# The norm between mixing and FFN: its sum of squares is built from totals gathered during the output projection, and one pass forms the FFN's input

## The diff under test

During the projection, ScalarE now squares each of the tiles 0 to 6 out of PSUM (into a ring of four buffers, `m_squares`) before it copies it, and VectorE gathers three totals over the tiles: `m_sq` (squares), `m_gained` (squares by g*g) and `m_cross` (mix * x * g). That is four VectorE instructions a tile. The last tile is not added to the totals: its square and its product with x go to TensorE by themselves. TensorE sums the totals and the last tile over partitions for three rows, and adds the mean of x*x from sums that were kept since the first norm (`x_kept`). VectorE makes the second norm's variance from these rows with the first root. After that one pass over the tiles does everything: the normed term, the add into x, the scaling for the FFN and the rest `lo`. The squares of x on ScalarE, the second round of `sums` with its idle matmuls and the idle matmuls ahead of the first spread are gone. `tiles_behind` multiplies three FFN tiles along with the pass, the third two steps behind, and `last_rows(0, 1)` moves into its third step. Chunk 2 is split without waiting for x.

```diff
+            def tiles_behind(weights, rhs, outs, ready, n_rounded, between):
+                lags, w, o = (0, 0, 2), [None] * 3, [None] * 3
+                for step in range(KT + lags[-1]):
+                    steps = [(i, step - lags[i]) for i in range(3) if 0 <= step - lags[i] < KT]
+                    for i, k in steps:
...
+                        pe.wait_ge(sem("hi_rounded"), n_rounded + k + 1)
+                        begun = mm(o[i], hi[:, k, :], rhs.hi(k), k == 0, False)
+                        if k == (KT - 1 if i else 0):
+                            begun.then_inc(sem("split_used"), 1)
+                        mm(o[i], lo[:, k, :], rhs.hi(k), False, False)
+                    for i, k in steps:
+                        pe.wait_ge(sem(ready), k + 1)
+                        last = mm(o[i], w[i][0][:, k, :], rhs.lo(k), False, k == KT - 1)
...
+                    between(step)
...
-            sums("sum_post_mix", sq8, "sq_post_mix")
-            spread_rs("sum_post_mix", 4, KEEP_RSTD)
...
             last_rows(0, 0)
-            sums("sum_pre_ffn", sq8, "sq_pre_ffn", 0, KEEP_SUMS)
-            spread_rs("sum_pre_ffn", 4, KEEP_RSTD)
-            last_rows(0, 1)
+            spread_rs("sum_post_mix", 3)
+            rstd_of["sum_post_mix"] = n_rs[0]
+            spread_rs("sum_pre_ffn", 4, KEEP_RSTD, v_rs2)
...
             for k in range(KT):
+                if k < KT - 1:
+                    filled(act, "mix", k)
+                    if k >= 4:
+                        act.wait_ge(sem("mix_summed"), k - 3)
+                    f(m_squares[k % 4], PSB[bank_of("mix", k)], ACT.Square).then_inc(sem("mix_squared"), 1)
                 evac("mix", k, xn[:, k, :])
+            last_mod_row(0, 0)
             rstd()
-            last_mod_row(0, 0)
-            squares_of_x(lambda k: A(SQ1 + k * T), "sq_pre_ffn")
-            rstd()
+            n_x[0] += KT
+            rstd(v_rs2)
...
+            for k in range(KT - 1):
+                square, g = m_squares[k % 4], S("g_post_mix", k)
+                dve.wait_ge(sem("mix_squared"), k + 1)
...
+                    link(tt(m_sq, m_sq, square, ALU.add))
+                    stt(m_gained, square, gain_sq[:, k:k + 1], m_gained, ALU.mult, ALU.add).then_inc(sem("mix_summed"), 1)
                 emptied(dve, "mix", k)
-                tt(sq(k), n_(k), n_(k), ALU.mult).then_inc(sem("sq_post_mix"), 1)
-            rs = rstd("sum_post_mix", 1.0 / D, 1e-6)
-            add_normed(n_, "g_post_mix", "sum_post_mix", rs)
+                link(tt(m_x, n_(k), x_(k), ALU.mult))
+                last = ts(m_cross, m_x, g) if k == 0 else stt(m_cross, m_x, g, m_cross, ALU.mult, ALU.add)
...
-            rs = rstd("sum_pre_ffn", 1.0 / D, 1e-6)
-            scaled_parts(in_ff, "sum_pre_ffn", rs, lambda k: S("g_pre_ffn", k), "ffn_in_ready")
...
-            split_after(w_ff, 3 * NF, "mix", KT - 1, KT)
+            split_after(w_ff, 3 * NF, "mix", KT - 1, None)
```

More of the change, by code:

```diff
@@ L244, in build @@
         SQ1 = WK
+        m_sq, m_gained, m_cross, m_x = [A(SQ1 + i * T) for i in range(4)]
+        m_squares = [A(SQ1 + (4 + i) * T) for i in range(4)]
+        x_row = A(SQ1 + 4096, P)
         in1 = Tiles("in1", KT, WK, x_hi)
@@ L396, in build @@
         v_rs = tiny[:, T:2 * T]
+        v_rs2 = tiny[:, 380:508]
         sm_o = [0]
@@ L416, in build @@
         sel4 = small(1)
+        x_kept = small(NT)
+        gain_sq = small(KT)
         c_last = small(32)
@@ L511, in token_sums, with spread_rs @@
                 close(last, what)
-            def spread_rs(what, b=4, idle=0):
+            def spread_rs(what, b=4, idle=0, rs=v_rs):
                 n_rs[0] += 1
@@ L520, in spread_rs @@
                 for j in range(4):
[L521 removed]
+                    last = mm(o[:, j * P:(j + 1) * P], C("ident", P, 32 * j, 32 * j + 1).to_broadcast([P, P]), rs[:, 0:P])
                 close(last, ("rs", what))
@@ L996, in sums, with column @@
                 token_sums(what, names, lambda k: (sem(ready), k + 1), b, between)
-            sq8 = [A(SQ1 + k * T) for k in range(KT)]
-            sums("sum_post_mix", sq8, "sq_post_mix")
-            spread_rs("sum_post_mix", 4, KEEP_RSTD)
+            o = open_("x_row", 0, 1)
+            for j in range(4):
+                last = mm(o[32 * j:32 * j + 32, 0:P], x_kept[:, j:j + 1].to_broadcast([P, 32]), C("ident"))
+            close(last, "x_row")
+            def column(k, weights):
+                return C("ones", P, 0, 32) if weights is None else weights[:, k:k + 1].to_broadcast([P, 32])
@@ new lines, in _ @@
+            g_mix = S("g_post_mix", 0, KT)
+            totals = [("sum_post_mix", 4, m_sq, KT - 1), ("sum_gained", 2, m_gained, KT - 1), ("sum_cross", 7, m_cross, KT)]
+            o_sum = {}
+            for what, b, total, n in totals:
+                o_sum[what] = open_(what, 0, b)
+                pe.wait_ge(sem("mix_summed"), n)
+                for j in range(4):
+                    mm(o_sum[what][32 * j:32 * j + 32, 0:P], column(0, None), total[:, j * P:(j + 1) * P], True, False)
+            for what, tile, weights, n in (("sum_post_mix", m_squares[3], None, KT + 1), ("sum_gained", m_squares[3], gain_sq, KT + 1),
+                                           ("sum_cross", m_x, g_mix, KT + 2)):
+                pe.wait_ge(sem("mix_summed"), n)
+                for j in range(4):
+                    last = mm(o_sum[what][32 * j:32 * j + 32, 0:P], column(KT - 1, weights), tile[:, j * P:(j + 1) * P], False, True)
+                close(last, what)
@@ new lines, in _ @@
+            filled(dve, "x_row")
+            ts(x_row, PSB[bank_of("x_row")][:, 0:P], 1.0 / D, 1e-6, ALU.mult, ALU.add).then_inc(freed("x_row"), 1)
+            k = KT - 1
+            emptied(dve, "mix", k)
+            tt(m_squares[3], n_(k), n_(k), ALU.mult).then_inc(sem("mix_summed"), 1)
+            tt(m_x, n_(k), x_(k), ALU.mult).then_inc(sem("mix_summed"), 1)
+            invert_variance("sum_post_mix", 1.0 / D, 1e-6)
+            v = v_tmp[:, 0:P]
+            dve.wait_ge(sem("rstd_ready"), rstd_of["sum_post_mix"])
@@ new lines, in _ @@
+            for what, first in (("sum_gained", True), ("sum_cross", False)):
+                filled(dve, what)
+                total = PSB[bank_of(what)][:, 0:P]
+                last = tt(v, total, v_rs[:, 0:P], ALU.mult) if first else stt(v, total, 2.0, v, ALU.mult, ALU.add)
+                last.then_inc(freed(what), 1)
+                emptied(dve, what)
+            link(tt(v, v, v_rs[:, 0:P], ALU.mult))
+            emptied(dve, "x_row")
+            link(stt(v, v, 1.0 / D, x_row, ALU.mult, ALU.add))
```

61 lines of the change are left out of this document (54 added, 7 removed).

## What the kernel has to compute

```
mix = jnp.concatenate([y_ssd, y_rwkv], axis=-1) @ w_out          # 512 x 1024
h   = x + mix * rsqrt(mean(mix*mix) + 1e-6) * g_post_mix
hn  = h * rsqrt(mean(h*h) + 1e-6) * g_pre_ffn
u   = causal_conv3(hn @ ffn_w_up)                                # 5632 columns
f   = (silu(gate(u)) * val(u)) @ ffn_w_down
```

## The kernel as it stood

| what | us |
|---|---|
| median of 3 runs | 1709.05 (1707.17 to 1713.39) |
| the profiled execution, its own time | 1703.58 |
| its span, from the first to the last instruction | 1701.6 |
| TensorE busy | 1645.1 (97% of the span) |
| VectorE busy | 1135.0 (67%) |
| GpSimd busy | 685.3 (40%) |
| ScalarE busy | 517.7 (30%) |
| from the last matmul of mix to the first of the FFN | 433.64 to 454.91: 21.3 |

### One profiled run, no edit

The page is one execution under the profiler, slowest core; times in us unless marked ns, Lnnn a source line. Parts: engine busy times, 40 slices in busy tenths (PEclk is TensorE's granted clock), DMA queues, the critical chain, the costliest instruction groups (busy, mean ns, idle before and its releaser), DMA issues.

```text
span 1701.6 us, 29189 instructions
## 1 busy us (share of the span) xinstructions
PE 1645.1 (97%) x11994; PEld 1292.8 (76%) x11994; DVE 1135.0 (67%) x1543; ACT 517.7 (30%) x790; POOL 685.3 (40%) x382
## 2 busy tenths in 40 slices
PE   8999889999999999999999999999999999999998
PEld 6888678767688888887688888877878767666665
DVE  6959887756577667667684387488455436666674
ACT  4122445422232222222410132221330034444542
POOL 4775000025266666666265634245455640000000
PEclk9999999999999999999999999999999999999999
DMA  6223621232242222222232212114212255888883
GB/s 259 100 99 121 230 98 53 77 103 68 94 175 99 99 95 86 93 96 99 95 104 75 100 51 75 50 50 142 75 58 88 78 239 219 330 329 346 342 331 150
DMA packets 34229, 232.64 MB, mean 137 GB/s; under 512 B 4156, under 2 KB 4412, under 8 KB 8264
## 3 DMA queue, kind: packets, MB, share of 16 engines
q1 hardware_dynamic: 30240, 214.48, 34.8%
q10 hardware_dynamic: 2296, 12.35, 1.8%
q0 software_dynamic: 1584, 4.21, 0.7%
HBM read 223.08 MB, written 9.52 MB: 137 GB/s over the span
## 4 chain that ended last, share of the span: by engine, by line
PE 80%; DVE 12%; DMA 3%; ACT 3%; issue 1%; POOL 1%; SPq 0%; DVEq 0%; POOLq 0%; ACTq 0%
PE psum L461 79%; DVE arena L1829 4%; DMA arena<-units 3%; DVE arena L1835 2%; ACT arena L1411 1%; PE psum L465 1%; DVE arena L1832 1%; DVE in_lo L1829 1%; DVE expert_lo L1829 1%; DVE residual L1829 0%; ACT expert_hi L1411 0%; DVE arena L2512 0%; DMA arena<-x 0%; DVE smalls L2507 0%; DVE tiny L1843 0%
## 5 line engine op out<-in xcount | busy, mean ns | idle before, releaser
L1411 ACT ACTIVATE arena<-psum 128x512 f32<-128x512 f32 (+1 forms) x279 | 143.3, 530 | 596.4 <-PE psum L461 523.1
L1835 DVE SCALAR_TENSOR_TENSOR arena<-arena,fixed_data 128x512 f32<-128x512 f32 x138 | 196.2, 1424 | 54.0 <-ACT arena L1411 47.3
L461 PE MATMUL psum<-arena 64*64 64x64 f32 (+6 forms) x2852 | 210.8, 257 | 15.1 <-DVE arena L1829 9.2
L461 PE MATMUL psum<-normed_hi,w_in_hi 128*128 128x512 f32 x488 | 192.8, 395 | 1.1 <-POOL w_in_lo L2765 0.6
L1829 DVE TENSOR_TENSOR arena<-arena,psum 128x512 f32<-128x512 f32 (+2 forms) x200 | 112.7, 588 | 121.4 <-PE psum L461 89.0
L461 PEld LDWEIGHTS psum<-arena 64*64 64x64 f32 (+4 forms) x2852 | 141.2, 143 | 67.6 <-issue 45.1
L461 PE MATMUL psum<-normed_hi,w_in_lo 128*128 128x512 f32 x488 | 190.2, 390 | 0.0
L461 PE MATMUL psum<-in_lo,w_in_hi 128*128 128x512 f32 x488 | 190.0, 389 | 0.0
L2765 POOL TENSOR_TENSOR w_ff_lo<-weight_ring,w_ff_hi 128x1024 fp32r<-128x1024 f32 x65 | 172.3, 2651 | 5.4
L2765 POOL TENSOR_TENSOR w_in_lo<-weight_ring,w_in_hi 128x1024 fp32r<-128x1024 f32 x61 | 154.6, 2535 | 5.1
L2763 POOL TENSOR_SCALAR w_in_hi<-weight_ring 128x1024 fp32r<-128x1024 f32 x61 | 72.3, 1186 | 171.5 <-PE psum L461 155.5
(11 more groups left out here) (301 smaller groups left out, 3491.6 us busy)
## 6 DMA issues: line engine op xcount, KB each, us to landing
weight_ring<-units SPq DMA_DIRECT2D x124, 1024.0 KB, 4.9
arena<-units SPq DMA_DIRECT2D x55, 1024.0 KB, 7.7
normed<-units SPq DMA_DIRECT2D x20, 1024.0 KB, 7.9
slots<-arena ACTq DMA_DIRECT2D x7, 516.0 KB, 9.4
arena<-slots SPq DMA_DIRECT2D x7, 516.0 KB, 5.9
fixed_data<-fixed ACTq DMA_DIRECT2D x1, 2944.0 KB, 10.3
arena<-x SPq DMA_DIRECT2D x4, 512.0 KB, 6.2
normed<-decays ACTq DMA_DIRECT2D x1, 2048.0 KB, 6.8
```

Of the source, the lines that this page charges most:

```text
L461: return nc.tensor.matmul(o, l, r, start=start, stop=stop)
L1411: return nc.scalar.activation(o, i, func, **kw)
L1835: return V.scalar_tensor_tensor(o, a, s1, b, op0, op1)
```

## On the chip

Change in run time: +0.59%.

The changed kernel takes 1714.82 us (median of 20 executions, 1712.06 to 1719.74), the kernel before, timed beside it, 1704.89 (20 executions, 1699.92 to 1719.06). The ratio is 1.0059, 95% interval 1.0048 to 1.0070: slower by 9.9 us, clear of no change, though the interval reaches down to 0.48%. The prediction said 1720, from 1709 + 11. Of the 5.2 us between 1720 and 1714.8, 4.1 lie in the base (1709 was the median of three runs, 1704.9 is that of twenty) and 1.1 in the size of the change.

A forecast was written before the change was run, and what follows sets the result against it. TensorE bounds the kernel except a 21.3 us stretch between projection and FFN, where VectorE and GpSimd take turns. 10.4 - 10.4 (A, B) + 9.1 (C, D) + 2 (E) = +11 us on 1709 gave 1720, range over the cases 1704 to 1727.

The forecast's parts named there:

- likeliest case: Whole kernel: the worked-out sum of +11 us, 0.55 for +9 to +13, likeliest time 1720, own range 1716 to 1725.
- A: Projection: VectorE's gathering, taking turns with GpSimd's splits, ends 10.4 us late.
- B: Gathering's end to first FFN input: saved sums, square round and add pass gain 10.4 us; first FFN matmul stays about 454.9.
- C: One pass over the tiles, VectorE 2.52 us a tile plus chunk 2's split: third FFN tile 5.9 us longer.
- signs: Trace after: among others, gathering ending near 444.7, first FFN matmul near 455, a pause of about 3 us before the fourth tile.
- D: Ahead of the fourth FFN tile: TensorE waits 3.2 us for GpSimd's split of chunk 3, released later than before.
- E: Last sums, modulation rows and spread: TensorE's clock falls to 0.50 after a long pause, 2 us (0 to 3).
- The gathering keeps up: Rival, projection: VectorE not held as counted, lateness 0, no long TensorE pause; -1.3 us, 1708; chance 0.24.
- Late but hidden: Rival: gathering 8 us late instead of 10, clock stays up, chunk 2 falls into gaps; +4.5 us, 1713.5; chance 0.14.
- Worse: Rival, pass: lower clock holds into it, cold matmuls outlast VectorE, 3 to 5 us more; +15, 1724; chance 0.07.

The follow-up runs named there:

- e1: Changed kernel, with GpSimd's split of FFN chunk 1 held until VectorE's last product: 1.0055 of the kernel before.
- e4: Changed kernel, VectorE gathering only the squares over the tiles (12 instructions instead of 28, part of the second norm left out): 1.0045 of the kernel before.
- e7: Changed kernel, tiles 6 and 7 summed directly by TensorE and chunk 1's split held until VectorE's last product: 1.0001 of the kernel before.
- e2: Changed kernel, with the row matmuls issued behind the first spread and their copy behind the root: 1.0074 of the kernel before.
- e14: Changed kernel, with idle matmuls in all of TensorE's waits: 1.0048 of the kernel before.
- e3: Changed kernel, with a place of its own for weight chunk 3, so its split is released one tile step earlier: 1.0067 of the kernel before.
- e6: Changed kernel, with two FFN tiles instead of three multiplied along with the pass: 1.0027 of the kernel before.
- e11: Changed kernel with four FFN tiles along, tiles 6 and 7 direct to TensorE, chunk 1's split held, rows moved, idle matmuls added: 0.9994 of the kernel before.
- e10: Changed kernel with four FFN tiles along, separate places for the weight chunks, both row sets right behind the mixing: 1.0011 of the kernel before.
- e13: As e11, but the third and fourth FFN tiles follow three and four steps behind instead of two and three: 1.0008 of the kernel before.

## Review

### Why the prediction was right, and where it wasn't

**The whole.** Slower by more than 0.5% was given 0.60, and 0.59% was measured, with an interval that reaches just below the 0.5%. The likeliest case's sum was 11 us, the trace shows 9.6; the time of 1714.8 lies below that case's own 1716 to 1725 because of the base. That the sum came so near is in part luck, as errors in it cancel: A and B together cost 2.9 us less than I had put down, C half a microsecond more, and of the clock's 2 us about 1 lay where I had it, while 1.9 on the fourth tile were not in the sum at all. It is luck as well that the times named as signs, 444.7 for the gathering's end and 455 for the first FFN matmul, were met to 0.3 us: the mixing ended 2.4 us later in this execution, and counted from there both came about 2 us earlier than I had said.

**A, the gathering.** The mechanism is shown by e1, e4 and e7; its size was too large. I had the last product end 12.6 us after the mixing, it ended at 10.2. Two terms of the count made that: the five splits took 20.1 us in turn with VectorE (408.41 to 428.48), not 21.6, because the first went through in 3.55 and the next two in 3.98 and 4.05 instead of 4.3; and chunk 1's split cost VectorE 2.7, not its full length of 3.45. The Trainium skill, page "SBUF — State Buffer", section "SBUF: two separate sides", has the two engines hold a shared pair of ports for a whole instruction; by that, an instruction of 0.75 us that meets a running half of 2.71 ends behind it. The trace agrees with the 2.77 beside the half at 421.52.

**B, the hand-over.** 9.1 us from the gathering's end to the FFN's first input (444.69 to 453.79), 8.7 predicted. Since A was smaller, the FFN starts 1.9 us earlier than before, where I had it unchanged. The chain has the links that I named, the rows and their copy ahead of the root among them (445.67 to 449.17). What I had not counted is how little slack the second spread has: in e1, e2 and e4, where VectorE comes earlier, it waits 0.9 to 1.3 us for it.

**C, the pass.** The last rest came 21.45 us after the first input began (453.79 to 475.24) against 21.2 predicted, with chunk 2's split in it as described. From the FFN's first matmul to the third tile's end it cost 6.4 more than before; 5.9 had been predicted. About half of the excess of 0.5 is gone where idle matmuls fill the waits, as e14 has 22.73 for that stretch where the changed kernel has 22.96; the other half is open.

**D, the wait.** 3.24 against 3.2, ended by GpSimd, down to 0.99 where chunk 3 waits for less (e3) and gone where the third tile is not multiplied along (e6).

**E, the clock.** 2 us were put on the sums, rows and spread; e14 shows about 1 there. What I did not see is that D's own pause brings the clock down once more, and that the 24 matmuls behind it cost 1.9 us. The step that failed is this one: step D's pause was priced at its length alone, 3.2 us, where it cost 3.24 and 1.9 behind it. The Trainium skill, page "TensorE: Matmul & The Clock Gate", section "HAM oscillation — how this bites in real kernels", tells of a kernel in which the matmuls behind each of its waits start at the lower clock again. The trace agrees by the 0.51 inside the fourth tile.

**The rivals.** "The gathering keeps up" is out: VectorE was done with its 28 instructions 8.7 us after the mixing, and TensorE stood for 7.11 of them. "Late but hidden" had A at 8 instead of 10, near the 8.1 that the gathering was late by the trace (8.70 after the mixing, where the square stood at 0.65 before), but it needed a full clock and a free chunk 2, and neither came. "Worse" had its condition, a clock of 0.50 from 455.20 to 462.00, but not its price of 3 to 5 us: VectorE was still what TensorE waited for there (1.21 us at 458.59), and the whole stretch was 0.5 us longer than predicted.

### What to carry to other kernels

Work that is moved onto VectorE beside GpSimd's splits has to be counted in GpSimd's instructions, not in its own durations: here two VectorE instructions per split, and a blocked one costs as long as the half-split it meets. A pause of TensorE can cost more than its length: the new wait of 3.24 us was worth 5.2 with the lower clock behind it, while behind the waits of 0.99 in e3 and 1.15 in e11 the clock stayed at 1.00. It pays to give a long one idle matmuls, or better to remove its cause. Multiplying more tiles along with a slower producer helped here only where the weights of all of them, and of the next, were released before the last step: with three of the four along it cost 2 us against two (e6). With all four, the stretch from the first FFN matmul to the fourth tile's end fell from 33.6 to 24.8 us where the splits lay ahead of the pass (e10), and to 28.0 where they lay in it (e11).

### What the runs showed of the hardware that I had not expected

VectorE's small instructions are blocked almost as long as its large ones (1.41 and 2.77 above). In e10 the splits fell on the 128x128 ones of the variance:

```profile
451.71 1.11 DVE L1899 TENSOR_TENSOR tiny<-tiny 128x128 f32<-128x128 f32 x1
452.85 2.40 DVE L1905 SCALAR_TENSOR_TENSOR tiny<-tiny,arena 128x128 f32<-128x128 f32 x1
```

Both took 0.29 in the changed kernel. And the clock fell without a pause as long as the 3.24 us one: in e13 a stretch in which TensorE was busy for 1.70 of 4 us, its longest wait 1.71 us, was followed by 0.57.
